# Reversing the order of expert passes, with a new fill schedule, in a fused two-block kernel

**Profiler page.** One profiled execution on the slowest core, in us unless ns is written; L12 is line 12 of the kernel. 1 busy time (PEld: TensorE's weight loads), 2 busy tenths in 40 slices (PEclk: granted clock), 3 DMA queues, 4 the chain that ended last, 5 costly groups with the idle time before them and its releaser, 6 DMA issues.

```text
span 1817.5 us, 22204 instructions
## 1 busy us (share of the span) xinstructions
PE 1604.3 (88%) x9361; PEld 1088.3 (60%) x9361; DVE 520.2 (29%) x1274; ACT 339.2 (19%) x698; POOL 0.2 (0%) x4
## 2 busy tenths in 40 slices
PE   5799859889978999799989988986889999979797
PEld 2555649768876444346433655745676675867465
DVE  2200173530225123212332130034343231020581
ACT  2210230121021011120112000022112122121371
POOL 0000000000000000000000000000000000000000
PEclk9999975899978999999999999996899999989898
DMA  9667840222226889898998979873313313423000
GB/s 361 254 266 280 334 175 1 79 109 97 89 95 273 352 332 367 349 380 347 385 411 352 392 323 375 334 279 138 139 47 139 136 50 139 151 92 119 21 1 24
DMA packets 52289, 390.24 MB, mean 215 GB/s; under 512 B 6135, under 2 KB 13464, under 8 KB 14424
## 3 DMA queue, kind: packets, MB, share of 16 engines
q1 hardware_dynamic: 40384, 341.85, 47.5%
q10 hardware_dynamic: 11800, 46.90, 6.6%
HBM read 387.69 MB, written 1.05 MB: 214 GB/s over the span
## 4 chain that ended last, share of the span: by engine, by line
PE 76%; DMA 8%; DVE 7%; ACT 4%; issue 2%; PEld 1%; SPq 0%; ACTq 0%; PEldq 0%; DVEq 0%
PE bank L654 14%; PE bank L1367 11%; PE bank L1382 9%; PE bank L2256 7%; DMA work<-in_moe_w_up 5%; PE bank L2273 4%; PE bank L1482 3%; PE bank L1487 3%; PE bank L512 2%; PE bank L2242 2%; PE bank L2286 2%; PE bank L683 2%; PE bank L1089 2%; PE bank L1077 2%; PE bank L834 1%
## 5 line engine op out<-in xcount | busy, mean ns | idle before, releaser
L654 PE MATMUL bank<-H,ring 128*128 128x256 f32 (+1 forms) x928 | 245.3, 425 | 18.2 <-DVEq L288 8.2
L654 PEld LDWEIGHTS bank<-H,ring 128*128 128x128 f32 x928 | 179.3, 195 | 78.8 <-issue 49.3
L2256 PE MATMUL bank<-ring,work 128*32 128x512 f32 (+1 forms) x768 | 136.8, 624 | 22.9 <-DMA work<-in_moe_w_up 10.7
L1367 PE MATMUL bank<-H,work 128*128 128x256 f32 x512 | 117.2, 387 | 0.0
L1367 PE MATMUL bank<-H,ring 128*128 128x256 f32 x512 | 113.3, 382 | 0.0
L1367 PEld LDWEIGHTS bank<-H,work 128*128 128x128 f32 x512 | 97.7, 194 | 20.6 <-issue 7.5
L1367 PEld LDWEIGHTS bank<-H,ring 128*128 128x128 f32 x512 | 98.4, 192 | 13.7
L2256 PEld LDWEIGHTS bank<-ring,work 128*32 128x32 f32 (+1 forms) x768 | 37.4, 121 | 106.9 <-issue 84.6
L1382 PE MATMUL bank<-work,H 128*128 128x512 f32 x192 | 85.9, 596 | 0.0
L1382 PE MATMUL bank<-ring,H 128*128 128x512 f32 x192 | 83.0, 592 | 0.0
L2273 PE MATMUL bank<-ring,work 128*32 128x512 f32 (+1 forms) x384 | 67.9, 609 | 3.6 <-issue 3.4
(11 more groups left out here) (397 smaller groups left out, 2076.8 us busy)
## 6 DMA issues: line engine op xcount, KB each, us to landing
ring<-in_moe_w_gate SPq DMA_DIRECT2D x48, 1024.0 KB, 9.2
ring<-in_moe_w_up SPq DMA_DIRECT2D x48, 1024.0 KB, 8.3
ring<-in_moe_w_down SPq DMA_DIRECT2D x48, 1024.0 KB, 9.7
work<-in_ab_w_in ACTq DMA_DIRECT2D x28, 1024.0 KB, 9.4
ring<-in_ab_w_in SPq DMA_DIRECT2D x14, 2048.0 KB, 8.1
ring<-in_ada_w SPq DMA_DIRECT2D x12, 2048.0 KB, 9.5
ring<-in_w_in SPq DMA_DIRECT2D x12, 2048.0 KB, 8.2
ring<-in_w_mod SPq DMA_DIRECT2D x12, 2048.0 KB, 8.9
```

Of the source, the lines that this page charges most:

```text
L654: mm = nc.tensor.matmul(bank[i % NB][:, 0:n], weight(c, k, j * P, (j + 1) * P), rhs(k), start=(k == 0), stop=(k == kt - 1))
L1367: mm = nc.tensor.matmul(b[:, j * T:(j + 1) * T], w_k(m, n, k, at, at + P), H[:, k, m.s], start=(k == 0), stop=(k == DT - 1), skip_group_ch ...
L2256: mm = nc.tensor.matmul(bank[b][rows, :], gath[:, k, rows], half_slot[(load_at[n + half] + e) % NHALF][:, (k % 4) * 512:(k % 4 + 1) * 512] ...
```

**Old kernel.**

- time, median of 3: 1819.24 us (1818.96 to 1830.89)
- the profiled execution's own time: 1819.24 us
- its span: 1817.5 us
- TensorE matmul busy: 1604.3 us (88%)
- VectorE / ScalarE busy: 520.2 us / 339.2 us
- HBM read: 387.69 MB, 214 GB/s over the span
- matmuls of gate and up (L2256), busy: 136.8 + 61.4 us
- expert passes in the trace: about 582 to 1227 us

**Computes.**

```python
hid = (silu(einsum('td,edf->tef', t, w_gate[gi]))
       * einsum('td,edf->tef', t, w_up[gi])
       * combine[:, gi, :, None])
out = out + einsum('tef,efd->td', hid, w_down[gi])
```

**Patch.** The six slim passes come first and the four wide ones last. A slim pass takes 18 body steps in place of 17, a wide pass 2 in place of 4. VectorE gives the ring of weight buffers back to the next stage's loads in two increments: one after the last pass's up projection was used, one after its down projection; before, both came after the down projection.

```diff
-        PASSES = [(2 * i, 2) for i in range(N_WIDE // 2)] + [(N_WIDE + 4 * i, 4) for i in range((NX - N_WIDE) // 4)]
+        PASSES = [(N_WIDE + 4 * i, 4) for i in range((NX - N_WIDE) // 4)] + [(2 * i, 2) for i in range(N_WIDE // 2)]
...
-        FILL_FOUR, FILL_TWO = (2, 2, 2, 2, 1, 2, 2, 2, 2), (0, 0, 1, 1, 0, 1, 0, 1, 0)
+        FILL_FOUR, FILL_TWO = (2, 2, 2, 2, 2, 2, 2, 2, 2), (0, 0, 0, 1, 0, 1, 0, 0, 0)
...
-                if p < NPASS - 1:
+                if p == NPASS - 1:
+                    nc.vector.sem_inc(moe_ring_free, 1)
+                else:
                     take_gathered(p + 1)
...
                 if p == NPASS - 1:
-                    nc.vector.sem_inc(moe_ring_free, 2)
+                    nc.vector.sem_inc(moe_ring_free, 1)
```

**Forecast.** In the expert stage TensorE and the weight stream were taken as close limits, with slim passes waiting for weights. Minus 27, plus 16 and minus 5 gave minus 16 us, 15 of it taken: 1804 us, range 1785 to 1822.

**Outcome.** New time over old: 1.0085, so slower.

The changed kernel takes 1835.94 us (median of 11; 1830.0 to 1850.9) against 1823.32 us for the kernel before (median of 11; 1815.43 to 1830.89). The ratio is 1.0085, 95% interval [1.0056, 1.0113]: slower by 0.6 to 1.1%, outside the forecast range and on the other side of no change. It is the ratio of the means of the runs (1838.56 and 1823.16 us); the medians alone, 12.6 us apart, give 1.0069.

What follows compares the result with a forecast made beforehand.

Steps and rivals of the forecast that it cites:

- The wide passes: Four wide expert passes, freed of nearly all body steps (24 us): some 132 us in place of about 159, minus 27 us.
- The slim passes: Slim expert passes take over 24 us of body work; already waiting for weights, they lose only the bytes' time, plus 16 us.
- the rival: Late slim passes, TensorE-bound, stall on ScalarE and VectorE; 24 us come on top, about 1838 us; slower by over 1%: 0.09.
- The norms: End of the body: two norm matmuls 9 us apart get other work beside their wait in wide passes, minus 5 us.
- The ring: Earlier release of the weight ring behind the experts: saves nothing visible, as the chain there shows no wait for weights.

**Why the prediction was wrong.**

The prediction was 1804 us, a gain of 15 on the first runs' 1819; measured are 1835.94 us against 1823.32, a loss of 12.6 us between the medians and of 0.85% [0.56, 1.13] by the ratio. In what follows a wide pass does two experts and a slim pass four; the body is the second block's first layer, whose steps stand between the expert steps, with the mLSTM's short matmuls among them.

**The wide passes: right in sum.** It said that without most of the body's steps they would need 132 us in place of 159, some 33 each. They took 133.35 us in place of 158.83. Some luck is in it: it put the moved work at 24 us, where 29.6 us of busy time left, and the single passes took 36.9, 36.0, 32.4 and 28.1 us.

**The slim passes: the step that failed.** It said that they wait for weights already, so that what they lose by taking over 24 us of matmuls is only the time of the added bytes, 16 us. They became 35.5 us longer (485.6 to 521.1 us): 31.1 us of TensorE's work and 4.4 us of its idle time. This is the main cause of the measured outcome: TensorE, not the weight stream, bounds the slim passes for most of their time, so the 29.6 us of work taken out of the wide passes was paid in full where it went. That is why no gain came; the loss on top of it is mostly waiting in the traces, as told below. Two numbers show the cause. With half of every expert load left out, the slim passes of the kernel before shrank by only 23.2 us, from 485.6 to 462.4. And with half loads in both kernels the change still makes the slim passes 32.2 us longer, so what they lose is not the bytes' time.

The waits for weights were there, but gave nothing in sum: 19.8 us before, 19.2 us after. With the new fill schedule alone, wide passes still first, they fell to 13.6 us, so added work can fill some of them. With the slim passes first, 7.9 us of such waits stand in the first pass; with one wide pass put back at the front they are 14.8 us. Neither of these two kernels was faster than the one before: in both, the mLSTM's short matmuls wait about 13 us for VectorE in place of 5.6, and the same instructions kept TensorE busy 7 and 11 us longer.

The misreading has a place. The prediction took a 16 us piece of the chain of waits, a load of up weights, for 16 us of waiting. The chain follows what released a step, and a load in it covers the whole time that the load was under way; meanwhile TensorE did the work queued ahead. Inside those 16 us, from 752.70 to 768.67 us, TensorE stood still for weights twice, 5.31 and 1.53 us; the 5.3 us are the longest such wait in the whole stage before. The stretches had told the same: 4 to 8 us of idle time in each of two slim passes of some 75 us, and that from every cause.

**The waits that the work took with it: not in the sum, but in the rival.** TensorE's idle time in the expert stage went from 55.1 to 63.7 us, and this is most of the 10.0 us by which the stage grew. The mLSTM's short matmuls wait for VectorE 14.2 us in place of 5.6. With half loads it is 13.9 against 5.3 us, and the stage is still 6.8 us longer at equal work (586.5 and 586.9 us), so these waits do not need the stream. In the wide passes these matmuls stood mostly singly, among expert matmuls long enough for VectorE to answer in between; in the slim passes they stand two at a point. That this is why they wait is argued, not shown: three quarters of one kind (48 of 64 matmuls of L1446) stood in slim passes before as well and waited 0.3 us there, so it also matters which steps meet. Nor do these waits alone set the time: with the schedule changed alone they are 12.9 us and the kernel takes 1828.3 us, with the order changed alone 9.4 us and 1849.2 us.

The strongest rival that the prediction named was the moved work on top and TensorE stalled by the other engines in the late slim passes. Its 1838 us came near, partly by luck: with its 24 us the forecast's terms, minus 27, plus 16 and minus 5, make plus 8, or 1827 us. And the mLSTM's waits stand in the first four slim passes; in the last one TensorE was busy 92.62 of 92.78 us.

**The norms: half right.** It said that the body's norm matmuls, 9 us apart at its end, would have other work beside them in the wide passes (minus 5). The waits of the norm matmuls, 3.7 us, and one of the output projection, 2.0 us, are gone; the scatters of the passes wait 9.0 us where they waited 5.7, so 2.4 us are left of it.

**The ring: nothing against it.** The earlier release of the weight buffers to the next stage was said to save nothing. The stages behind the experts took 588.3 us in place of 590.5, but 586.9 us with the schedule changed alone, without that release, so the 2.2 us are not its doing as far as the traces tell. It was not run by itself.

**Order or schedule.** With the order changed alone the kernel took 1849.2 us, with the schedule changed alone 1828.3 us, against 1823.5 us before: the order is what costs. Whether the new schedule, with the earlier release, softens it is not certain, as the intervals of the ratios, 1.0127 and 1.0085, overlap. With one wide pass put back at the front it still took 1840.1 us, so the start of the stream by itself is not the cause either.

**What stays open.** With half loads the changed kernel's loss against the kernel before falls from 0.85% to 0.49%, uncertain by 0.51%, and that of the order alone from 1.27% to about the same. So some of the loss may need the stream, and more of it with the old schedule; the uncertainty is as large as the part in question. In the profiled execution of the changed kernel only 3 us of this show. Its 11 timed runs had a granted clock of 0.919 to 0.934, median 0.927, where 15 runs of the kernel before had 0.927 to 0.937, median 0.935; a lower clock goes with the loss, but which wait brings it down in the slower runs was not seen in a trace. At 0.934 and 0.935 two runs of the changed kernel took 1830.0 and 1829.1 us and four of the kernel before 1820.6 to 1827.3 us, so a few us of loss are there at equal clock.

The Trainium skill, "Perfetto Trace Analysis", section "Optimization Strategy", says that where the most-contended engine changes over time, interleaving those regimes may help. Here both kinds of pass had the same one, TensorE, busy in 93% of the wide and 91% of the slim time (148.18 of 158.83 us and 441.12 of 485.61), and interleaving differently gained nothing. The same section says to find the gaps of the engine in question and what it waits for; TensorE's waits for weights, 19.8 of the 485.6 us of the slim passes, would have told ahead that the stream does not bound them for most of their time.

**What to carry to other kernels.**

Before work is moved into a stretch "that waits anyway", add up the idle time of the engine that will do the work, by what ends it: that sum, not the length of a load in the critical chain and not the busy share of the DMA engines, is the most that can be hidden, and here none of it was, in sum. Work moved between two stretches that the same engine bounds gained nothing, and the short steps that depend on another engine brought new waits along. To know whether a stream is a bound, halve its bytes and leave the compute as it is: here 100 MB less gave 1.3%.

**What was not expected of the hardware.**

A wait for weights cost more than its length. In the timeline of the changed kernel's TensorE (start us, us, what, in brackets the idle time before), the up projection of the first slim pass after 6.23 us of waiting:

```profile
622.68 1.07 PE L2256 MATMUL bank<-ring,work 128*32 128x512 f32 x2 [6.23 <-DMA work<-in_moe_w_up]
...
627.21 0.60 PE L2256 MATMUL bank<-ring,work 128*32 128x512 f32 x2
```

The matmuls take 1.07 us at first and 0.60 us at the end of the step; the 32 of this step took 5.55 us in the chain where undisturbed ones take 3.57. Stretches of the same kernel, ahead of the wait, behind it and after that (columns as before, the granted clock third from the end):

```profile
600.00:616.00 16.00, 15.67 (x94) 7.98 (x87) 1.29 (x6) 3.79 (x8) 0.00 (x0) 1.00 1.01 419
622.68:626.10 3.42, 3.42 (x17) 0.79 (x20) 0.00 (x0) 0.00 (x0) 0.00 (x0) 0.50 1.02 422
627.20:632.00 4.80, 4.80 (x45) 3.96 (x38) 0.69 (x1) 0.59 (x1) 0.00 (x0) 1.00 1.00 416
```

The granted clock was 1.00, then 0.50 after the 6.23 us in which TensorE stood still, then 1.00 again: the two levels of 2.4 and 1.2 GHz. The Trainium skill, "TensorE: Matmul & The Clock Gate", section "What's actually happening", has these two states; the three rows agree. That step alone lost 2 us, a third of the wait, on top of it. The same instructions of the stage took TensorE between 584.7 us (order alone with half loads) and 600.5 us (one wide pass first), the mean clock of their slim passes being 0.99 and 0.95.
